# When the q projection's cosine and sine tables are loaded

## The edit

The two loads of rope_in for q1 (one for each tile, 128 rows of 128 numbers, 64 KB each) are issued by SyncE in k1's unit U = 16, behind the stores of unit 15, and no longer in sp_pass of q1, where they came behind the stores of unit 19 and ahead of chunks 6 and 7 of g1's weight. sp_late is not changed: called with first = True it waits for the turns of the passes before (pass 0's) and nothing else. The bytes, the buffers and the semaphores that count the loads are the same.

```
             if p and not early(p) and not ahead(p) and not prepared(p):
                 for j in range(2):
                     sp_load(e, p, j, 0, j, True)
-            sp_late(e, p, 0, 0, 0, True)
+            if not (is_own(p) and is_rope(q)):
+                sp_late(e, p, 0, 0, 0, True)
...
                     if not (first and j == 0):
                         sp_store(e, p, L - 1, 1 - j)
-                    if not (last and j == 1):
+                    if not (last and j == 1) and not (is_own(p) and is_rope(q)):
                         sp_late(e, p, L + 1, i, 1 - j, first and j == 0)
...
                 if p == MOD_PASS:
                     sp_mod(e, U)
+                if U == NU_C - 4 and is_own(p + 1):
+                    for j in range(2):
+                        sp_late(e, p + 1, j, 0, j, True)
                 if U == NU_C - 3 and not is_own(p + 1):
```

## What the kernel has to compute

```
q, k, v, g = split(h @ w_in)          # latent tokens; context tokens give k and v too
q = axial_rope(split_qk(q), rows, cols)     # each half of a head turned by cos and sin of its position
k = axial_rope(split_qk(k), rows, cols)
p = softmax(q k^T / 8);  a = p[map 0] - lam * p[map 1]
o = rmsnorm(a v) * (1 - lam_init) * silu(g)
x = x + gate * rmsnorm(o @ w_out)
```

## The kernel as it stood

| What | Value |
|---|---|
| median of 3 runs | 1683.97 us (1683.32 to 1687.18) |
| the profiled execution, its own time | 1685.46 us |
| its span on the slowest core (5) | 1683.7 us |
| spans of the other cores | 1671.0 to 1680.0 us |
| granted TensorE clock, mean of core 5 | 0.986 |
| TensorE busy with matmuls | 1627.3 us, 97% of the span |
| VectorE, ScalarE, GpSimd busy | 54%, 32%, 35% |
| chain that ended last, by engine | PE 81%, DMA 6%, DVE 6%, ACT 3%, SPq 2%, issue 2%, POOL 1% |

### Profiler output for the unedited kernel

The page is one execution under the profiler, slowest core; times in us unless marked ns, Lnnn a source line. Parts: engine busy times, 40 slices in busy tenths (PEclk is TensorE's granted clock), DMA queues, the critical chain, the costliest instruction groups (busy, mean ns, idle before and its releaser), DMA issues.

```text
span 1683.7 us, 21976 instructions; the slowest of 8 cores (1671.0 to 1683.7 us)
## 1 busy us (share of the span) xinstructions
PE 1627.3 (97%) x8358; PEld 1366.2 (81%) x8358; DVE 900.8 (54%) x1455; ACT 532.0 (32%) x935; POOL 590.9 (35%) x550
## 2 busy tenths in 40 slices
PE   6999999999999999999999999999999998899997
PEld 1788888888888888888888888888888886688886
DVE  5766663787634544444221244444355545379972
ACT  2433232222112222222222233323122223278871
POOL 0333332332433333332344431111133332158863
PEclk9899999999999999999999999999999999889999
DMA  9777877788774545554744435545555545856631
GB/s 287 213 232 232 246 216 194 219 233 216 207 207 131 182 136 164 171 138 131 225 175 172 167 124 175 162 151 163 145 174 176 181 156 178 269 196 210 223 129 51
DMA packets 188942, 309.65 MB, mean 184 GB/s; under 512 B 14541, under 2 KB 115301, under 8 KB 188837
## 3 DMA queue, kind: packets, MB, share of 16 engines
q1 hardware_dynamic: 188262, 306.15, 59.0%
q0 software_dynamic: 576, 2.10, 0.4%
HBM read 210.27 MB, written 97.92 MB: 183 GB/s over the span
## 4 chain that ended last, share of the span: by engine, by line
PE 81%; DMA 6%; DVE 6%; ACT 3%; SPq 2%; issue 2%; POOL 1%; ACTq 0%; DVEq 0%; POOLq 0%
PE ps L1680 34%; PE ps L1940 17%; PE ps L2534 12%; PE ps L2787 2%; PE ps L2800 2%; DMA w_raw<-in_w 2%; PE ps L2788 2%; PE ps L2759 2%; PE ps L2501 1%; PE ps L2502 1%; PE ps L2477 1%; PE ps L2499 1%; PE ps L1649 1%; ACT prob L2868 1%; PE ps L2514 1%
## 5 line engine op out<-in xcount | busy, mean ns | idle before, releaser
L1680 PE MATMUL ps<-whi,a_all 128*128 128x512 f32 x1856 | 515.4, 394 | 5.1 <-DVE a_all L1526 3.6
L1680 PEld LDWEIGHTS ps<-whi,a_all 128*128 128x128 f32 x1856 | 345.6, 189 | 76.4 <-issue 7.6
L1940 PE MATMUL ps<-a_all,whi 128*128 128x512 f32 (+1 forms) x1280 | 317.8, 369 | 0.8 <-DVE y_out L2029 0.7
L1680 PE MATMUL ps<-wlo,a_all 128*128 128x512 f32 x928 | 287.6, 391 | 0.0
L1940 PEld LDWEIGHTS ps<-a_all,whi 128*128 128x128 f32 x1280 | 227.5, 189 | 40.9 <-DVE y_out L2029 1.2
L1680 PEld LDWEIGHTS ps<-wlo,a_all 128*128 128x128 f32 x928 | 175.1, 189 | 37.5
L1940 PE MATMUL ps<-a_all,wlo 128*128 128x512 f32 (+1 forms) x640 | 183.4, 368 | 0.0
L2534 PE MATMUL ps<-whi,a_all 128*128 128x512 f32 x576 | 181.9, 408 | 0.0
L1940 PEld LDWEIGHTS ps<-a_all,wlo 128*128 128x128 f32 x640 | 116.0, 189 | 20.0
L1413 ACT ACTIVATE a_all<-a_raw 128x1024 fp32r<-128x1024 f32 x57 | 60.2, 1056 | 220.2 <-DVE a_raw L1518 205.5
L1265 POOL TENSOR_TENSOR wlo<-w_raw,whi 128x1024 fp32r<-128x1024 f32 (+1 forms) x48 | 112.1, 2336 | 47.9 <-ACT whi L1279 46.9
(11 more groups left out here) (208 smaller groups left out, 2357.4 us busy)
## 6 DMA issues: line engine op xcount, KB each, us to landing
w_raw<-in_w SPq DMA_DIRECT2D x60, 512.0 KB, 6.4
x_in_s<-in_x_all SPq DMA_DIRECT2D x36, 512.0 KB, 5.5
k_st<-kT SPq DMA_DIRECT2D x16, 1152.0 KB, 11.3
hT<-a_raw SPq DMA_DIRECT2D x34, 512.0 KB, 3.4
a_raw<-hT SPq DMA_DIRECT2D x64, 256.0 KB, 4.8
gate_post<-in_ada_wT SPq DMA_DIRECT2D x32, 512.0 KB, 5.9
kv<-y_out SPq DMA_DIRECT2D x18, 512.0 KB, 7.7
a_raw<-hT SPq DMA_DIRECT2D x18, 512.0 KB, 6.6
```

What stands on the lines that cost most here:

```text
L1680: mm = e.matmul(y_ps[j][:, b, :], a[:, k, :], w[:, k, b * HB:(b + 1) * HB], start=(k == 0 and a is x_hi and w is hi), stop=(k == KC - 1 an ...
L1940: mm = e.matmul(y_ps[j][:, a, 0:nt * P].rearrange("p (t n) -> p t n", n=P), w[:, k, cols], a_all[:, 0:nt, x, k, :], start=(k == 0 and x == ...
```

## Measured

The edit hardly moved the run time (-0.3%).

The changed kernel is 0.3% faster: the ratio of its times to those of the kernel before is 0.997, 95% interval 0.9958 to 0.9982, from 16 runs of each. Some executions of any program on eight cores are slowed by a lower clock on one die; they are left out of every ratio and median given here. A second, smaller set gave 0.9976 (0.9956 to 0.9995). Of 1684 us these are 5.1 and 4.0 us; 5.7 were forecast. The first set has medians of about 1682 us now and about 1687 before, so the median of three runs that the prediction started from, 1683.97, was 3 us low; its 1678.2 lies 4 us too low mostly for that.

What follows compares the result with a forecast made beforehand. TensorE bounds the kernel, stopping 3.45 and 2.51 us for late rope tables. Earlier tables give -5.71 us, added loads cost 0: profiled 1685.46 becomes 1679.75, or 1678.2 us set against the 1683.97 median; range 1675.2 to 1682.6.

Steps and rivals of the forecast that it cites:

- t_cos 5.71 us earlier: VectorE's t_cos in q1, released by tile 0's product, starts at 1411.27 and not 1416.98.
- The first stop gone, with slack: TensorE's 3.45 us stop before transposing q's tile 0 vanishes; y_out ends 2.3 us before TensorE comes.
- The second stop, about 1.9 us: TensorE before g1's first matmul: about 1.9 us idle left, g1 starting at 1425.03 and not 1430.74.
- I take the trace's own 3.70 and 3.29, since each load's neighbours move with it: Landing times of g1's weight chunks 6 and 7, assumed unchanged at 3.70 and 3.29 us when issued earlier.
- The prediction's own sign of being wrong: Wrong if whi 6 or whi 7 of g1's weight waits over 5 us from issue to landing.
- the weight loads take the table's place: Rival, chance 0.20: chunk 6 issued while chunk 5 is on its way; 5.63 us each, gain 3.4, 1680.6 us.
- wlo 4 just in time and blocked until y_out ends: VectorE's wlo 4: whi 4 ends at 1414.80, GpSimd's y_out holds the shared port until 1417.02, wlo 4 ends 1418.12.
- the -7.5 us for a kernel without it: Without the port lock wlo 4 would end at 1416.1 and g1 start at TensorE's own 1423.2: -7.5 us, not -5.71.
- Two loads in unit 16 at no cost: Rope loads in SyncE's gap behind unit 15's stores: cost bounds 0, and 0.5 us if stores or gather are held; 0 taken.
- The shift carried to the end: Behind g1, attention's first scores and the loads they need move along, so the whole gain is kept.
- The clock stays up: Rival, chance 0.17: after one 1.9 us stop before g1 TensorE keeps full clock, 1.6 us more: -7.3 us, 1676.6.
- the late loads at some 7 us: Upper end of the range, 1682.6 us: g1's weight chunks 6 and 7 landing in some 7 us.

Runs made afterwards that it cites:

- light: Changed kernel with loads of chunks 3 to 5 of g1's weight cut to 256 of 1024 columns; q1 to g1 25.33 us (changed 26.02).
- nolock: Changed kernel with y_out of q's first tile added on VectorE ahead of wlo 3, not on GpSimd; q1 to g1 25.86 us (changed 26.02).
- eight: Changed kernel with six more 64 KB loads in unit 16 behind the two; unit 16 to q1 25.62 us (changed 25.10).
- wide_before: Kernel before, tables late, with chunks 6 and 7 of g1's weight loaded into idle gate_post; q1 to g1 28.51 us (before 30.97).
- wide_after: Changed kernel with chunks 6 and 7 of g1's weight loaded into idle gate_post; 1674.0 us against 1683.5 before, ratio 0.9941.

## Review

### Why the prediction held, and the step that missed

- **t_cos 5.71 us earlier: right.** It came 5.78 earlier on the mean and 5.63 on core 5, released by the product.
- **The first stop gone, with slack: right**, on all eight cores. y_out ended at 1415.55 + 3.23 = 1418.78 on core 0, and TensorE came at 1420.37 + 0.62 = 1420.99, 2.2 us later; 2.3 were worked out.
- **The second stop, about 1.9 us: missed.** It was 2.2 to 4.4 us, 3.1 on the mean. The step that failed is "I take the trace's own 3.70 and 3.29, since each load's neighbours move with it". They don't: chunk 6 took 4.56 and chunk 7 4.22 us on the mean. The wait for the tables had kept these two loads in a quiet stretch, and without it they are slowed by the traffic of chunks 3 to 5 (light). The prediction's own sign of being wrong, over 5 us from issue to landing, showed on one core of eight (core 7, 5.82 and 5.47 us). The rival "the weight loads take the table's place" had the mechanism right and the size too large; its note that chunk 7 "meets only chunk 6" is true of the core's own weight loads, and chunk 7 came later all the same. With the measured landing of chunk 7 (0.9 above 3.29) the sum would have been 4.8 us, and 4.5 to 5.0 were measured.
- **wlo 4 just in time and blocked until y_out ends: half right.** On core 0 its whi was late (ready at 1417.83, 2.45 us behind t_sin's end at 1415.38 and not 1.1), and it cost nothing, because y_out ran until 1418.78 anyway and wlo 4 ended 1.1 us behind that, at 1419.87, as in the kernel before. The blocking itself is there, as nolock shows (3.49 us for three against 5.64). Its price did not come out: the -7.5 us for a kernel without it assumed the same landing. In nolock chunk 7 went out 0.86 us sooner, and g1 came 0.16 us sooner than in the changed kernel.
- **Two loads in unit 16 at no cost: right**, 25.10 against 25.21, and by eight an estimate of under 0.2 us. Of its two bounds the one that acts is the gather's, as eight shows.
- **The shift carried to the end: right.** 227.2 against 227.5 us from the scores on, and the first scores still wait 0.30 us and for no transfer.
- **The clock stays up: this rival fell.** Behind g1's start 5 of 8 cores took 24.5 us or more to the scores before, 7 of 8 in the changed kernel and 5 in its second profile, the others 23.2. In wide_before and wide_after, where TensorE stopped for at most 1.9 us ahead of g1, none did, so the longer stop is the likely reason. The length alone doesn't decide it: in the changed kernel core 3 fell behind a stop of 2.20 us while core 5 stayed up behind 2.34, and core 6 of eight fell behind 1.83 us ahead of q1. The 1.6 us lost to a fall were sized right (24.8 against 23.2). On core 0, windows from g1's start:

```profile
1427.20:1429.00 1.80, 1.80 (x5) 1.42 (x5) 1.80 (x2) 0.22 (x1) 0.00 (x0) 0.50 0.00 0
1429.00:1430.70 1.70, 1.70 (x6) 1.36 (x5) 1.70 (x4) 0.00 (x0) 0.09 (x1) 0.62 0.94 264
1430.70:1432.00 1.30, 1.30 (x7) 1.04 (x7) 0.90 (x1) 0.00 (x0) 1.30 (x1) 1.00 1.00 274
```

The clock column (the last but two) is at 0.50 and 0.62, then 1.00, as on core 5 before.
- **A sum in the range.** The upper end, 1682.6, is called the late loads at some 7 us. By the prediction's own chain 7 us give 1682.0, and 1682.6 needs 7.6. Nothing hangs on it, as the landings were under 5 us on the mean.

### What to carry to other kernels

Follow a late transfer to the next things in line before pricing its cure: here TensorE's two stops had one cause, but the second was held by two more loads standing behind it, and freeing those as well was worth about as much again (4.3 and 3.7 us in the two profiles). A landing time read from a trace holds for the traffic of that moment; when a wait goes, ask which transfers move into whose stretch, and count the other cores' as well as long as nothing rules them out. And look for a buffer that is idle in the stretch before sharing slots: two unused parts of another tile took the whole stop away.

### What the runs showed of the hardware

- A load of 512 KB landed 3.5 us after its issue where chunks 3 to 5 were out of the way (before, light), and in the changed kernel's two profiles and eight in 4.9, 4.6 and 4.8 us on the four earliest cores and 3.4 to 3.7 us on the others. The Trainium skill's page "HBM Reference", section "Specifications (TRN2)", says that the two cores of a domain share its bandwidth. No run here shows that this is the reason: the order of the cores fits it, and fits the traffic of all eight cores as well.
- The stops of TensorE ahead of q1, of q's transposes and of g1, in all twelve profiles, and the granted clock in the 3.5 us behind each: of 82 stops of 0.2 to 1.75 us none was followed by a lower clock, of 15 of 1.75 to 2.0 us 4 were, of 68 of 2.0 to 3.5 us 43, of 28 longer ones 27.
- Six small loads in a row were issued in 2.80 us, 0.47 each, while the two ahead of them had taken 1.86.
